# A two-layer trunk with a top-2-of-8 expert layer: routing on VectorE, an earlier one-hot matrix and hidden copy, and high parts first

## The chip, the cores and the metric

The kernel runs on 1 core of one Trainium2 chip. The metric is the device time of one execution in microseconds (us), as the median of several runs. Work is on five engines: TensorE (PE, its weight loads PEld), VectorE (DVE), ScalarE (ACT), GpSimd (POOL), and SyncE (SP), which issues most of the loads.

## The reference

Two layers for 256 tokens of width 1024 in float32. The first has two kinds of attention and a dense SwiGLU, the second has differential attention and the expert layer, which the change is about:

```python
def swiglu(x, w_gate, w_up, w_down):
    return jnp.dot(jax.nn.silu(jnp.dot(x, w_gate)) * jnp.dot(x, w_up), w_down)
...
def moe_swiglu(x, w_router, w_gate, w_up, w_down):
    ...
    logits = jnp.dot(xt, w_router).astype(jnp.float32)
    top_logit, top_e = lax.top_k(logits, TOP_K)
    gate = jax.nn.softmax(top_logit, axis=-1)
    ...
        return swiglu(xb, w_gate[e], w_up[e], w_down[e])
    ...
    y_rows = y_rows * row_w[:, None].astype(y_rows.dtype)
    out = jax.ops.segment_sum(y_rows, row_tok, num_segments=n_tok)
...
            x = layer_norm(ALPHA * x + ffn, o_ln2_g[i], o_ln2_b[i])
```

There are 8 experts of hidden width 3584, and `TOP_K` is 2. Only the pairs of token and expert that were chosen count, and no pair may be lost whatever the counts of the experts are.

## The kernel before

Attention and the dense parts take the first 430 us and are not touched. Behind them the eight experts run one after another at **places** 0 to 7 of an order that is found on the chip from the counts. At an even place stands a **large** expert (`expert`, 128 rows of tokens), at an odd one a **small** one (`small_expert`, 64 rows, `CAP`). Loops over pairs of places do 0 to 5 (`Fori(0, PAIRS - 1)` on each engine); places 6 and 7 are written out behind them. Tokens beyond a place's rows would be done in a further loop (`again=True`), which these inputs do not enter.

An expert has 42 **units** of weights, 128x2048 float32, 1 MB each, in the order `EXP_ORDER`: for each of seven chunks of the hidden width gate 0, gate 1, up 0, up 1, and down 0, down 1 of the chunk before. SyncE loads a unit into a ring `raw` of 14 slots as soon as the unit that was there has been split. ScalarE copies it to a rounded high part `whi` (L1315 in a large expert, L1640 in a small one), VectorE subtracts that for the low part `wlo` (`lo`, L1705), TensorE multiplies. Both parts have three buffers, and each iteration `j` of an expert splits unit `j + 3` (`SPLIT_AHEAD`). The tokens have a high and a low part too (`xth`, `xtl`). A large expert takes three products (L696 high x high, L697 high x low part of the weight, L698 low x high), 4 of each per unit. A small one has high and low tokens side by side in 128 columns, so 4 matmuls with `whi` (L1269; L1219 for down) and 4 with `wlo` (L1274; L1219) do, and it already waits for `hi_rdy` ahead of the first four, counts `hi_used` behind them, and waits for `lo_rdy` ahead of the rest.

The hidden part of a chunk of a small expert goes through a chain: ScalarE copies gate and up sums out of the banks (`evacuated`, L1604, L1605), TensorE adds the two halves while turning them (`sums`, L1210), ScalarE makes silu (L1609), VectorE the product (L2163), ScalarE the high part of it (`hidden_pair_hi`, L1613), VectorE the low part (`hidden_pair_lo`, L2169), and TensorE takes both for down. The order of each engine is written out by hand: what stands between which two splits is fixed by the `if` lines on `j`, `what`, `half` and `c`.

Ahead of the experts, VectorE finds each token's two experts and the place in each. GpSimd then finds the order of the experts, the row that each token has in `x_slots`, the gates and the row of each result (`route`, `picks`, L583 to L644: many tiny operations, each waiting for the one before through a semaphore), scatters the tokens to `x_slots` and gathers the rows for each next expert (L668). VectorE turns these rows (L2070 for a large next expert, L2078 for a small one) near the end of the expert (`ROWS_TURN`). Results of places 0 to 6 go to `y_rows`, and are picked by row at the end (`picked_sum`). The expert at place 7 is added through a one-hot matrix instead: VectorE makes it in place 7 at `j == 0` (`one_hot_last`, L2052), TensorE turns it at `j == 1` (`turn_onehot`, L1200), ScalarE copies it out at `j == 2`, and at `j == 6` ScalarE begins the sum with `acc = ALPHA * x` (L1630).

```python
1269  r = mm(bank[:, :], xth[:, kt, 0:P], as_half(whi, j)[:, i, :], start=kt == 0, stop=False)
1279  if j == 1 and last:
1280      pe.wait_ge(oh_rdy, 2)
1281      turn_onehot()
```

Of the kernel before, what the change touches and what calls it, by code (L numbers as in the profile page):

```python
# [136 lines left out]
def trunk(nc, x_in, w_dense, w_moe, cst, bias_cst, vec_rows, sinks, b_forget, lam_rows, subln, w_router, out):  # L137
    with ExitStack() as ctx:
# [372 lines left out]
        def _(pool):  # L511
# [34 lines left out]
            chained = [0]  # L546

            def link(r):

                chained[0] += 1  # L550
                r.then_inc(pool_self, 1)
                pool.wait_ge(pool_self, chained[0])

            cnt, key, rank, big, top, place, small, cap, row0, is_last, tmp8, not_last = r8
            first, both, pos = rt[3], rt[10], rt[11]
            second, over_cap, row, kept, product, gate_of = r16
            across, down8 = iota[:, 0:N_EXP].unsqueeze(1), iota[:, 0:N_EXP].unsqueeze(2)
            square = [P, N_EXP, N_EXP]

            def blocks(a):  # L560
                return a.unsqueeze(1).to_broadcast([P, TB, N_EXP])

            def experts(a):
                return a.unsqueeze(2).to_broadcast([P, TB, N_EXP])

            def fold(dst, t):

                link(pool.tensor_tensor(t[:, :, 0:4], t[:, :, 0:4], t[:, :, 4:8], ALU.add))
                link(pool.tensor_tensor(t[:, :, 0:2], t[:, :, 0:2], t[:, :, 2:4], ALU.add))
                link(pool.tensor_tensor(dst, t[:, :, 0:1], t[:, :, 1:2], ALU.add))  # L570

            def sum_to(dst, a, b):

                link(pool.tensor_tensor(product, a, b, ALU.mult))
                fold(dst.unsqueeze(2), product)

            def every_other(t, i):
                return t.rearrange("p (t i) -> p i t", i=2)[:, i, :]

            def route():  # L580

                pool.wait_ge(cnt_rdy, 1)
                link(pool.tensor_scalar(key, cnt, 16.0, None, ALU.mult))  # L583
                link(pool.tensor_tensor(key, key, con[:, C_KEY:C_KEY + N_EXP], ALU.add))
                link(pool.tensor_tensor(r64[0], key.unsqueeze(1).to_broadcast(square),
                                        key.unsqueeze(2).to_broadcast(square), ALU.subtract))
                link(pool.tensor_scalar(r64[0], r64[0], 0.5, None, ALU.is_gt))
                fold(rank.unsqueeze(2), r64[0])
                link(pool.tensor_scalar(big, rank, PAIRS - 1.5, None, ALU.is_gt))
                link(pool.tensor_scalar(top, rank, N_EXP - 1.5, None, ALU.is_gt))  # L590
                link(pool.tensor_tensor(small, big, top, ALU.subtract))
                link(pool.tensor_scalar(place, rank, 2.0, 2.0, ALU.mult, ALU.add))
                link(pool.tensor_scalar(tmp8, big, 1.0 - N_EXP, None, ALU.mult))
# [17 lines left out]
                for i, oh in enumerate((first, second)):  # L611
                    sum_to(r1[4], kept, oh)
                    r = pool.tensor_copy(every_other(x_to, i), r1[4])
                r.then_inc(x_to_rdy, 1)
# [1762 lines left out]
```

## Time and profile before

| what | us |
|---|---|
| median of 3 runs | 1387.47 (1387.28 to 1387.97) |
| the profiled execution | 1388.87 |
| its span | 1387.0 |
| TensorE busy | 1302.9 (94%) |
| VectorE busy | 1103.4 (80%) |
| ScalarE busy | 969.4 (70%) |
| GpSimd busy | 127.4 (9%) |

All times of rows are counted from the start of the span of one profiled execution. In a row of a timeline stand the start, the duration, the engine, the line of the program, the operation with its output and inputs, how many instructions were joined to one row (x4), and in brackets the idle time of the engine ahead of it with what ended it. In a row of groups stand the busy time, the mean ns of one instruction, the idle time ahead of them, and what ended it. In a row of time by stage stand the stretch, its length, the busy time of each engine, then the mean granted TensorE clock as a share of full speed, the DMA engines' busy share and the GB/s that they moved.

### The profile page before, as it was taken

To read this page: it belongs to the slowest core of one execution; us is meant where nothing else is said; L and a number is where in the kernel's file an instruction comes from. 1 tells how busy PE (TensorE), PEld (TensorE's weight loads), DVE (VectorE), ACT (ScalarE), POOL (GpSimd) and SP (SyncE) were. 2 spreads that over 40 slices of the span, in tenths; PEclk is the share of its full clock that TensorE was granted. 3 is DMA by queue.
4 is the path that set the end of the run, shared out by engine and by line. 5 is a ranking of instruction groups with operands and counts; after the bars stand their busy time and mean duration, and the time that the engine had idled before them with its cause. 6 is when DMAs were issued, how large, how long until landed. Compare 5 with 4: busy or idle time off the path is not lost.

```text
span 1387.0 us, 18320 instructions
## 1 busy us (share of the span) xinstructions
PE 1302.9 (94%) x6606; PEld 1072.6 (77%) x6606; DVE 1103.4 (80%) x980; ACT 969.4 (70%) x945; POOL 127.4 (9%) x156
## 2 busy tenths in 40 slices
PE   8999999999999997999899989899998989997985
PEld 8988888889888886776688866678876678886763
DVE  5647655575668886899888899988889999897896
ACT  6655444445666775888777798777788877777874
POOL 1200000000003994000000000000000000001000
PEclk9999999999999998999999999999999999998998
DMA  9925555545147999999999999999999999999950
GB/s 363 366 99 205 189 194 194 182 152 183 61 189 307 415 422 377 400 422 421 380 382 373 369 421 421 401 393 379 378 373 423 416 388 389 383 369 372 397 229 32
DMA packets 65185, 444.23 MB, mean 320 GB/s; under 512 B 7816, under 2 KB 8224, under 8 KB 13648
## 3 DMA queue, kind: packets, MB, share of 16 engines
q1 hardware_dynamic: 60336, 425.99, 78.3%
q0 software_dynamic: 4624, 17.03, 3.4%
q8 instruction: 59, 0.97, 0.3%
q14 instruction: 22, 0.18, 0.0%
q10 hardware_dynamic: 144, 0.07, 0.0%
HBM read 430.46 MB, written 12.59 MB: 319 GB/s over the span
## 4 chain that ended last, share of the span: by engine, by line
PE 64%; DVE 14%; issue 7%; POOL 6%; ACT 6%; DMA 2%; SPq 0%; DVEq 0%; ACTq 0%; POOLq 0%
PE ps L696 13%; PE ps L698 13%; PE ps L697 13%; DVE wlo L1705 10%; PE ps L760 6%; PE ps L1274 4%; PE ps L1269 4%; PE ps L761 3%; PE ps L1210 3%; ACT whi L1640 2%; PE ps L1219 1%; DMA raw<-w_dense 1%; ACT whi L1315 1%; ACT raw L1371 1%; PE ps L913 1%
## 5 line engine op out<-in xcount | busy, mean ns | idle before, releaser
L1705 DVE TENSOR_TENSOR wlo<-raw,whi 128x2048 fp32r<-128x2048 f32 x395 | 895.8, 2288 | 145.0 <-ACT whi L1315 136.5
L1315 ACT ACTIVATE whi<-raw 128x2048 fp32r<-128x2048 f32 x232 | 444.3, 1916 | 143.6 <-PE ps L698 136.4
L1640 ACT ACTIVATE whi<-raw 128x2048 fp32r<-128x2048 f32 x164 | 311.1, 1915 | 46.0 <-PE ps L1269 20.8
L696 PE MATMUL ps<-whi,xt 128*128 128x512 f32 (+1 forms) x616 | 243.2, 395 | 11.9 <-DVE wlo L1705 10.8
L698 PE MATMUL ps<-whi,xt 128*128 128x512 f32 (+1 forms) x616 | 239.4, 389 | 0.0
L697 PE MATMUL ps<-wlo,xt 128*128 128x512 f32 (+1 forms) x616 | 239.2, 388 | 0.0
L696 PEld LDWEIGHTS ps<-whi,xt 128*128 128x128 f32 x616 | 116.4, 189 | 37.2 <-DVE wlo L1705 12.6
L698 PEld LDWEIGHTS ps<-whi,xt 128*128 128x128 f32 x616 | 116.3, 189 | 24.2
L697 PEld LDWEIGHTS ps<-wlo,xt 128*128 128x128 f32 x616 | 116.5, 189 | 22.6
L1274 PE MATMUL ps<-wlo,xt 128*128 128x512 f32 x448 | 125.3, 402 | 9.0 <-DVE wlo L1705 6.8
L760 PE MATMUL ps<-xt,whi 128*128 128x512 f32 x352 | 124.7, 399 | 0.0
L1269 PE MATMUL ps<-whi,xt 128*128 128x512 f32 x448 | 124.6, 400 | 0.0
L1274 PEld LDWEIGHTS ps<-wlo,xt 128*128 128x128 f32 x448 | 82.1, 189 | 39.8 <-DVE wlo L1705 23.9
L696 PE MATMUL ps<-whi,hth 128*128 128x512 f32 x272 | 106.6, 392 | 0.5 <-DVE wlo L1705 0.5
L698 PE MATMUL ps<-whi,htl 128*128 128x512 f32 x272 | 106.0, 390 | 0.0
L697 PE MATMUL ps<-wlo,hth 128*128 128x512 f32 x272 | 105.9, 389 | 0.0
L761 PE MATMUL ps<-xt,wlo 128*128 128x256 f32 x352 | 98.8, 281 | 0.0
L1269 PEld LDWEIGHTS ps<-whi,xt 128*128 128x128 f32 x448 | 83.7, 191 | 17.1
L1219 PE MATMUL ps<-wlo,hth 128*128 128x512 f32 x192 | 58.6, 428 | 23.5 <-DVE wlo L1705 22.0
L760 PEld LDWEIGHTS ps<-xt,whi 128*128 128x128 f32 x352 | 66.1, 188 | 16.4
L1219 PEld LDWEIGHTS ps<-wlo,hth 128*128 128x128 f32 x192 | 33.7, 193 | 47.0 <-DVE wlo L1705 41.9
L668 POOL DMA_DIRECT2D biasb<-x_slots x28 | 15.3, 550 | 568.4 <-DVE ps L2070 331.3
(313 smaller groups left out, 1587.8 us busy)
## 6 DMA issues: line engine op xcount, KB each, us to landing
raw<-w_moe SPq DMA_DIRECT2D x336, 1024.0 KB, 8.2
raw<-w_dense SPq DMA_DIRECT2D x61, 1024.0 KB, 4.8
x_slots<-hth POOLq DMA_DIRECT2D x16, 256.0 KB, 12.0
raw<-vec_rows POOLq DMA_DIRECT2D x4, 1024.0 KB, 6.3
y_rows<-work SPq DMA_DIRECT2D x8, 512.0 KB, 8.6
raw<-w_dense SPq DMA_DIRECT2D x4, 512.0 KB, 6.9
biasb<-x_slots POOLq DMA_DIRECT2D x12, 128.0 KB, 7.2
x<-x_in SPq DMA_DIRECT2D x2, 512.0 KB, 5.5
```

The source lines that it names most:

```text
L696: mm(o, lh, rh, start=start, stop=False)
L697: mm(o, lh, rl, start=False, stop=False)
L698: return mm(o, ll, rh, start=False, stop=stop)
L760: mm(ps[bank + b][:, :], h[:, kt, c], xt[:, kt, :, :], start=kt == 0, stop=False)
L761: r = mm(ps[bank + b][:, 0:TOK], l[:, kt, c], xth[:, kt, :], start=False, stop=kt == KT - 1)
L1210: r = mm(ps[4][:, c0 + i * CAP:c0 + (i + 1) * CAP], src[:, i * P:(i + 1) * P], pair, start=True, stop=True)
L1219: return mm(ps[5 + nn][:, :], pair_of(c, 2 * half + r2), w, start=not low and c == 0 and half == 0 and r2 == 0, stop=low and c == EC - 1 a ...
L1269: r = mm(bank[:, :], xth[:, kt, 0:P], as_half(whi, j)[:, i, :], start=kt == 0, stop=False)
L1274: r = mm(bank[:, :], xth[:, kt, 0:P], as_half(wlo, j)[:, i, :], start=False, stop=kt == KT - 1)
L1315: A(unit(whi, j), raw[:, slot * UNIT:(slot + 1) * UNIT], ACT.Copy).then_inc(hi_rdy, 1)
L1640: A(unit(whi, j), raw[:, s * UNIT:(s + 1) * UNIT], ACT.Copy).then_inc(hi_rdy, 1)
L1705: dve.tensor_tensor(unit(wlo, j), raw[:, slot * UNIT:(slot + 1) * UNIT], unit(whi, j).bitcast(F32), ALU.subtract).then_inc(lo_rdy, 1)
```

## The change

It has four parts.

- Routing leaves GpSimd. VectorE does it in 13 steps (54 instructions), one behind each of 13 units of place 0 (`ROUTE_AT`). VectorE's loop is cut differently for this: place 0 stands alone, a loop runs twice over a small and a large expert (1 and 2, 3 and 4), and 5, 6 and 7 stand alone.
- The one-hot matrix for place 7 is made by VectorE behind place 5, turned by TensorE ahead of the first matmul of place 6, and copied out by ScalarE in place 6, which begins the sum `acc` there too, in two halves (`j` 8 and 14).
- In a small expert ScalarE's `hidden_pair_hi` stands one unit earlier, and for the last chunk both hidden parts stand one unit earlier on ScalarE and VectorE.
- A large expert does 8 matmuls with a unit's high part as soon as that is there, counts `hi_used`, waits for the low part, and does the 4 matmuls with it. ScalarE waits for `hi_used` and `lo_rdy` in place of `w_used`; VectorE waits for `w_used` itself.

```diff
+ROUTE_AT = (1, 2, 4, 5, 7, 8, 10, 13, 14, 16, 19, 22, 25)
...
 TensorE, expert
-                    pe.wait_ge(lo_rdy, e * PER_EXP + (N_DENSE + j + 1))
+                    pe.wait_ge(hi_rdy, e * PER_EXP + (N_DENSE + j + 1))
...
                         for i in range(4):
                             kt = 4 * half + i
-                            r = three(bank[:, :], xth[:, kt, 0:P], xtl[:, kt, 0:P], h[:, i, :], l[:, i, :],
-                                      kt == 0, kt == KT - 1)
+                            mm(bank[:, :], xth[:, kt, 0:P], h[:, i, :], start=kt == 0, stop=False)
+                            r = mm(bank[:, :], xtl[:, kt, 0:P], h[:, i, :], start=False, stop=False)
+                        r.then_inc(hi_used, 1)
+                        pe.wait_ge(lo_rdy, e * PER_EXP + (N_DENSE + j + 1))
+                        for i in range(4):
+                            kt = 4 * half + i
+                            r = mm(bank[:, :], xth[:, kt, 0:P], l[:, i, :], start=False, stop=kt == KT - 1)
                     r.then_inc(w_used, 1)
...
 TensorE, small_expert
-                    if j == 1 and last:
-                        pe.wait_ge(oh_rdy, 2)
-                        turn_onehot()
...
+            pe.wait_ge(oh_rdy, 2)
+            turn_onehot()
             expert(N_EXP - 2)
             small_expert(N_EXP - 1, PAIRS - 1, True)
...
 ScalarE, expert
+                    if before_last and j == 5:
+                        act.wait_ge(oht_ps, 1)
+                        A(ohot_t[:, :], ps[7][:, 0:256], ACT.Copy).then_inc(oht_rdy, 1)
+                    if before_last and j in (8, 14):
+                        tb = (8, 14).index(j)
+                        A(acc[:, tb, :], x[:, tb, :], ACT.Copy, scale=ALPHA).then_inc(acc_rdy, 1)
...
-                    hi(e * (16 * (PER_EXP // SLOTS)) + 16 * n, e * PER_EXP + (N_DENSE + j + 1), j, s)
+                    act.wait_ge(hi_used, e * PER_EXP + (j - 1 if again else j + 1))
+                    act.wait_ge(lo_rdy, e * PER_EXP + (N_DENSE + j + 1))
+                    hi(e * (16 * (PER_EXP // SLOTS)) + 16 * n, None, j, s)
...
 ScalarE, small_expert
-                    if j == 6 and last:
-                        A(acc[:, :, :], x[:, :, :], ACT.Copy, scale=ALPHA).then_inc(acc_rdy, 1)
...
-                    if (what, half) == ("up", 0) and c:
+                    if (what, half) == ("gate", 1) and c:
                         hidden_pair_hi(c - 1)
                     if j == PER_EXP - 4:
                         silu(EC - 1)
+                        hidden_pair_hi(EC - 1)
                     if j == PER_EXP - 3:
-                        hidden_pair_hi(EC - 1)
...
 VectorE
+            def route(step):
+
+                if step == 0:
+                    link(dve.scalar_tensor_tensor(out=key, in0=cnt, scalar=16.0, in1=con[:, C_KEY:C_KEY + N_EXP],
+                                                  op0=ALU.mult, op1=ALU.add))
+                    link(dve.tensor_tensor(r64[0], key.unsqueeze(1).to_broadcast(square),
+                                           key.unsqueeze(2).to_broadcast(square), ALU.is_gt))
+                    link(dve.tensor_reduce(rank, r64[0], AX_X, ALU.add))
...
+            def expert(e, again=False, first=False):
                 for j, (what, c, half) in enumerate(EXP_ORDER):
+                    if first and j in ROUTE_AT:
+                        route(ROUTE_AT.index(j))
...
+                    dve.wait_ge(w_used, e * PER_EXP + (N_DENSE + j + 1))
                     lo(e * PER_EXP + (N_DENSE + j + SPLIT_AHEAD + 1), j, moe_slot(j + SPLIT_AHEAD)[0])
...
                     if j == PER_EXP - 4:
                         product(EC - 1)
-                    if j == PER_EXP - 3:
                         hidden_pair_lo(EC - 1)
...
-                    if j == 0 and last:
-                        one_hot_last()
...
-            with dve.Fori(0, PAIRS - 1) as n:
-                expert(n * 2)
+            expert(0, first=True)
+            with dve.Fori(0, PAIRS - 2) as n:
                 small_expert(n * 2 + 1, n)
+                expert(n * 2 + 2)
+            small_expert(N_EXP - 3, PAIRS - 2)
+            one_hot_last()
             expert(N_EXP - 2)
             small_expert(N_EXP - 1, PAIRS - 1, True)
```

How rows move is shown at three places; `hth` and `xt` are the hidden parts, `htmp` the hidden part before its split, `work` the one-hot matrix or the second half of the sums.

ScalarE, one chunk of place 7; before, the copy L1613 stands behind two splits:

```order
L1609 ACTIVATE htmp<-ps 128x256
L1640 ACTIVATE whi<-raw 128x2048 x2
L1613 ACTIVATE hth<-htmp 128x4x64
L1640 ACTIVATE whi<-raw 128x2048
L1604 ACTIVATE htmp<-ps 128x512
```

and now (the same operations have the lines L1525, L1554, L1529 and L1520):

```order
L1525 ACTIVATE htmp<-ps 128x256
L1554 ACTIVATE whi<-raw 128x2048
L1529 ACTIVATE hth<-htmp 128x4x64
L1554 ACTIVATE whi<-raw 128x2048 x2
L1520 ACTIVATE htmp<-ps 128x512
```

One split has moved from ahead of the copy to behind it.

TensorE, the turning of the one-hot matrix; before, at the start of place 7, behind its second unit:

```order
L1269 MATMUL ps<-whi,xt 128x512 x4
L1274 MATMUL ps<-wlo,xt 128x512 x4
L1269 MATMUL ps<-whi,xt 128x512 x4
L1274 MATMUL ps<-wlo,xt 128x512 x4
L1200 MATMUL ps<-con,work 128x128 x2
L1269 MATMUL ps<-whi,xt 128x512 x4
```

and now, behind the loop that ends with place 5, ahead of the first unit of place 6:

```order
L1192 COMPARE_AND_BRANCH
L1109 MATMUL ps<-con,work 128x128 x2
L1082 MATMUL ps<-whi,xt 128x512
L1083 MATMUL ps<-whi,xt 128x512
L1082 MATMUL ps<-whi,xt 128x512
L1083 MATMUL ps<-whi,xt 128x512
L1082 MATMUL ps<-whi,xt 128x512
L1083 MATMUL ps<-whi,xt 128x512
L1082 MATMUL ps<-whi,xt 128x512
L1083 MATMUL ps<-whi,xt 128x512
L1088 MATMUL ps<-wlo,xt 128x512 x4
```

The two transposes have moved ahead by one expert; behind them a unit of the large expert shows its new order, eight with the high part and four with the low one.

VectorE, end of place 5 and start of place 6, now (L1616 is the split, L2160 the product, L2166 the hidden low part, L1971 the gathered rows, L2185 the output, L1962 the one-hot matrix):

```order
L2160 TENSOR_TENSOR htmp<-htmp,ps 128x256
L2166 TENSOR_TENSOR xt<-htmp,xt 128x4x64
L1616 TENSOR_TENSOR wlo<-raw,whi 128x2048 x2
L1971 TENSOR_TENSOR xt<-ps,xt 128x4x128 x2
L1616 TENSOR_TENSOR wlo<-raw,whi 128x2048
L2185 TENSOR_TENSOR work<-ps,work 64x512 x2
L1616 TENSOR_TENSOR wlo<-raw,whi 128x2048
L1962 TENSOR_SCALAR work<-con,posm 128x128 x2
L1616 TENSOR_TENSOR wlo<-raw,whi 128x2048 x4
```

The hidden low part stands directly behind the product, ahead of the split of unit 41, and the one-hot matrix behind the third split for place 6.

## Rows read from the trace of the kernel before

**Rows 1.** Time by stage, one stretch for each place from 0 to 7 (columns in line one)
```profile
core 0: us, PE busy (x) PEld busy (x) DVE busy (x) ACT busy (x) POOL busy (x), PEclk, DMA share, GB/s
435.90:564.80 128.90, 120.45 (x533) 99.30 (x534) 105.53 (x65) 87.73 (x59) 90.08 (x94) 0.96 1.01 408
564.80:676.00 111.20, 98.44 (x449) 74.42 (x447) 102.43 (x62) 92.90 (x76) 2.12 (x4) 0.98 1.01 410
676.00:793.80 117.80, 117.77 (x533) 97.49 (x534) 104.30 (x61) 87.97 (x58) 2.19 (x4) 1.00 0.98 372
...
1250.30:1374.00 123.70, 104.10 (x455) 79.17 (x453) 103.98 (x70) 92.18 (x77) 6.46 (x5) 0.93 0.70 276
```

**Rows 2.** Groups of VectorE in place 1
```profile
L2169 DVE TENSOR_TENSOR hth<-htmp,hth 128x256 fp32r<-128x256 f32 x6 | 2.6, 425 | 6.7 <-ACT hth L1613 6.7
```

**Rows 3.** Timeline of VectorE, place 1: start, duration, instruction, idle before and releaser
```profile
609.89 0.41 DVE L2163 TENSOR_TENSOR htmp<-htmp,ps 128x256 f32<-128x256 f32 x1
610.22 2.28 DVE L1705 TENSOR_TENSOR wlo<-raw,whi 128x2048 fp32r<-128x2048 f32 x1
613.76 0.42 DVE L2169 TENSOR_TENSOR hth<-htmp,hth 128x256 fp32r<-128x256 f32 x1 [1.25 <-ACT hth L1613]
```

**Rows 4.** Timeline of ScalarE, same stretch
```profile
609.67 3.76 ACT L1640 ACTIVATE whi<-raw 128x2048 fp32r<-128x2048 f32 x2 [0.68 <-PE ps L1269]
613.33 0.40 ACT L1613 ACTIVATE hth<-htmp 128x256 fp32r<-128x256 f32 x1
```

**Rows 5.** Timeline of TensorE, end of place 1 and start of place 2
```profile
669.40 1.50 PE L1219 MATMUL ps<-whi,xt 128*128 128x512 f32 x4 [2.52 <-DVE xt L2169]
670.70 1.91 PE L1219 MATMUL ps<-wlo,xt 128*128 128x512 f32 x4
672.40 1.58 PE L1219 MATMUL ps<-whi,xt 128*128 128x512 f32 x4
...
676.03 0.50 PE L696 MATMUL ps<-whi,xt 128*128 128x512 f32 x1 [1.12 <-DVE wlo L1705]
```

**Rows 6.** Timeline of VectorE, end of place 1
```profile
666.30 0.41 DVE L2163 TENSOR_TENSOR htmp<-htmp,ps 128x256 f32<-128x256 f32 x1
...
668.84 0.42 DVE L2169 TENSOR_TENSOR xt<-htmp,xt 128x256 fp32r<-128x256 f32 x1
```

**Rows 7.** Timeline of VectorE, end of place 5
```profile
1126.58 0.42 DVE L2169 TENSOR_TENSOR xt<-htmp,xt 128x256 fp32r<-128x256 f32 x1
...
1135.68 4.49 DVE L1705 TENSOR_TENSOR wlo<-raw,whi 128x2048 fp32r<-128x2048 f32 x2 [1.01 <-ACT whi L1640]
```

**Rows 8.** Timeline of TensorE, start of place 6
```profile
1132.48 0.40 PE L696 MATMUL ps<-whi,xt 128*128 128x512 f32 x1
```

**Rows 9.** Timeline of TensorE, place 0, the matmul behind its longest wait
```profile
545.42 0.79 PE L696 MATMUL ps<-whi,xt 128*128 128x512 f32 x1 [8.44 <-DVE wlo L1705]
```

**Rows 10.** Time by stage, the stretch behind that wait (columns as in rows 1)
```profile
540.30:550.50 10.20, 5.08 (x12) 4.01 (x13) 7.89 (x5) 0.00 (x0) 2.21 (x4) 0.50 1.01 350
```

**Rows 11.** Timeline of GpSimd, place 0
```profile
533.80 2.31 POOL L668 DMA_DIRECT2D biasb<-x_slots  x4 [0.43 <-POOL flag L644]
```

**Rows 12.** Groups of VectorE in place 0
```profile
L2078 DVE STREAM_TRANSPOSE ps<-biasb 128x512 f32<-128x512 f32 x1 | 0.7, 727 | 9.7 <-DMA biasb<-x_slots 9.7
```

**Rows 13.** Timeline of VectorE, a small operation of the router
```profile
427.67 0.23 DVE L2010 TENSOR_SCALAR biasb<-ps,biasb 128x8 f32<-128x8 f32 x1
```

**Rows 14.** Timeline of TensorE, start of place 7
```profile
1258.40 0.69 PE L1200 MATMUL ps<-con,work 128*128 128x128 f32 x2 [4.28 <-DVE work L2052]
```

**Rows 15.** Groups of VectorE in place 7
```profile
L1705 DVE TENSOR_TENSOR wlo<-raw,whi 128x2048 fp32r<-128x2048 f32 x40 | 90.0, 2286 | 4.9 <-ACT whi L1640 3.4 <-ACT whi L1315 1.2
...
L2163 DVE TENSOR_TENSOR htmp<-htmp,ps 128x256 f32<-128x256 f32 x7 | 2.9, 418 | 2.1 <-ACT htmp L1609 2.0
L2169 DVE TENSOR_TENSOR hth<-htmp,hth 128x256 fp32r<-128x256 f32 x6 | 2.5, 423 | 7.4 <-ACT hth L1613 7.4
```

**Rows 16.** Time by stage, three chunks of place 1 (columns as in rows 1)
```profile
601.10:646.70 45.60, 41.52 (x192) 31.46 (x192) 41.88 (x25) 38.67 (x31) 0.00 (x0) 1.00 1.01 421
```

More of the change, by code:

```diff
@@ L544, in gather_rows @@
                                         bounds_check=TOK - 1, oob_is_err=False).then_inc(ga_in, 16)
[L546 to L593, printed above, removed]
-                link(pool.tensor_tensor(place, place, tmp8, ALU.add))
-                link(pool.tensor_scalar(tmp8, top, -1.0 - N_EXP, None, ALU.mult))
-                link(pool.tensor_tensor(place, place, tmp8, ALU.add))
-                link(pool.tensor_tensor(r64[0], place.unsqueeze(1).to_broadcast(square),
-                                        down8.to_broadcast(square), ALU.subtract))
-                link(pool.tensor_scalar(r64[0], r64[0], 0.0, None, ALU.is_equal))
-                link(pool.tensor_tensor(r64[0], r64[0], across.to_broadcast(square), ALU.mult))
-                fold(tmp8.unsqueeze(2), r64[0])
-                pool.tensor_copy(order, tmp8).then_inc(order_rdy, 1)
-                link(pool.tensor_scalar(cap, small, 1.0 * CAP - P, 1.0 * P, ALU.mult, ALU.add))
-                link(pool.tensor_scalar(row0, place, 1.0 * P, -1.0, ALU.mult, ALU.add))
-                link(pool.tensor_tensor(over_cap, pos, blocks(cap), ALU.subtract))
-                link(pool.tensor_scalar(over_cap, over_cap, 0.5, None, ALU.is_gt))
-                link(pool.tensor_tensor(row, pos, blocks(row0), ALU.add))
-                link(pool.tensor_scalar(kept, over_cap, 4096.0, None, ALU.mult))
-                link(pool.tensor_tensor(kept, kept, row, ALU.add))
-                link(pool.tensor_tensor(second, both, first, ALU.subtract))
[L611 to L614, printed above, removed]
@@ L1151, in hidden_t, with down_hi, down_lo @@
                     r.then_inc(m_tr, 1)
[L1153 removed]
+                def down_hi(c, half, j, r2, n):
                     hh, hl = expert_hidden(c, 2 * half + r2)
[L1155 to L1157 removed]
+                    w = as_rows(whi, j)[:, r2, n * 512:n * 512 + 512]
+                    mm(ps[5 + n][:, :], hh, w, start=c == 0 and half == 0 and r2 == 0, stop=False)
+                    return mm(ps[5 + n][:, :], hl, w, start=False, stop=False)
+                def down_lo(c, half, j, r2, n):
+                    w = as_rows(wlo, j)[:, r2, n * 512:n * 512 + 512]
+                    return mm(ps[5 + n][:, :], expert_hidden(c, 2 * half + r2)[0], w, start=False,
+                              stop=c == EC - 1 and half == 1 and r2 == 1)
                 for j, (what, c, half) in enumerate(EXP_ORDER):
@@ L2125, in picked_sum, with blocks, sum_to @@
                                               op0=ALU.mult, op1=ALU.add))
-            def expert(e, again=False):
+            cnt, key, rank, big, top, place, cap, row0, is_last, not_last, tmp8 = r8[0:11]
+            second, over_cap, row, kept, product = r16[0:5]
+            across, down8 = iota[:, 0:N_EXP].unsqueeze(1), iota[:, 0:N_EXP].unsqueeze(2)
+            square = [P, N_EXP, N_EXP]
+            def blocks(a):
+                return a.unsqueeze(1).to_broadcast([P, TB, N_EXP])
+            def sum_to(dst, a, b):
+                link(dve.tensor_tensor(product, a, b, ALU.mult))
+                link(dve.tensor_reduce(dst, product, AX_X, ALU.add))
```

126 lines of the change are left out of this document (73 added, 53 removed).

## The prediction

> **What bounds the kernel now.** First I read the time by stage. Experts run one after another, at places 0 to 7; the even places are large (128 places, 12 matmuls 128x512 per 1 MB unit), the odd ones small (8 per unit), each with 42 units. In the large ones TensorE never stops: 117.77 us busy of 117.80 at place 2 [rows 1]. In the small ones it is busy 98.44 of 111.20 us, VectorE 102.43 [rows 1]. Three stretches stand out: place 0 lasts 128.9 us where place 2 lasts 117.8, and place 7 lasts 123.7 at a mean granted clock of 0.93, where place 1 lasts 111.2 at 0.98. So the large experts are bound by TensorE, the small ones by VectorE (42 splits of 2.28 us [rows 3]), and the ends of the sequence have waits of their own.
>
> The second view is what VectorE waits for in a small expert: 6.7 us before the six `hidden_pair_lo` (L2169), all on ScalarE's copy L1613 [rows 2]. The timelines show one chunk: VectorE ends its product at 610.30, splits one unit until 612.50, and then stands 1.25 us until the copy L1613 is there [rows 3]. That copy ran only at 613.33, behind two splits of 3.76 us that began at 609.67 [rows 4]. Its input was ready at 610.30; only ScalarE's order holds it.
>
> **The change, part by part.** The parts that every small expert sees come first.
>
> *Hidden copy one unit earlier.* It now stands behind the first of the two splits (3.76 us for both, so 1.9 for one), starts at about 611.5 and ends at 611.9; VectorE asks for it at 612.4. The wait goes: 6.7 us, and 4 x 0.08 us, since without a wait one instruction starts 0.08 before the end of the last (610.22 against 610.30 [rows 3]): 7.0 us per small expert. ScalarE gains no work. The cover is 0.5 us; were it gone, some of the wait would come back.
>
> At the end of the expert, hidden lower part and last split change places on VectorE. TensorE now waits 2.52 us there until 669.40 and then runs at half the granted clock, four matmuls in 1.70 us (670.70 to 672.40), where at the full clock they would take half of it, 0.21 us less for each [rows 5]. New order: product ends at 666.71 [rows 6], ScalarE's copy (0.40) at about 667.2, lower part (0.42) at 667.65 instead of 669.26, then the splits of unit 41 (until 669.9) and of the next expert's first unit (672.1). TensorE waits under 1 us, which I take as too little to lower its clock, ends at about 671.4 and can begin the next expert at 672.8, not at 676.03: 3.2 us. So places 1 and 3 give 10.2 us each (bounds 7.5 to 11). If the clock does fall, 9 matmuls cost 1.9 us each time; if the edge of TensorE's loop shows again as it may in the 1.12 us before 676.03 [rows 5], 1.1 us.
>
> *The one-hot matrix for the last expert.* It moves from place 7 to the border of places 5 and 6. VectorE makes it behind its third split for place 6, and TensorE waits for it ahead of its first matmul. Behind the hidden lower part (its end moved by the same 1.6 us, from 1127.0 to 1125.4 [rows 7]) stand: splits of 2.28 less 0.08 us for unit 41 and for new units 0, 1 and 2, gathering 1.28 and output 1.28, one-hot about 0.4: 1125.4 + 4 x 2.2 + 2.6 + 0.4 = 1137.2. In the trace the last of these splits starts at 1135.68 [rows 7] and so ends at 1137.9, which bounds it within 1 us. With two transposes TensorE starts place 6 at 1137.6 on this scale, where it started at 1132.48 before [rows 8]; against 7.05 us saved in the chunks of place 5 that is 1.95 us earlier. But TensorE stands for some 8 us there. The same length of wait, 8.44 us at place 0, was followed by a granted clock of one half [rows 9, 10], 1.2 of 2.4 GHz, for 12 matmuls; with the two transposes and the first matmul, which started late as well, I take 2.9 us. Places 5 and 6 together thus lose 0.9 us (bounds -3 if the clock holds and VectorE is a split earlier, +3 if the clock stays low for twice as long). The three ScalarE copies that come into place 6 lie beside TensorE; ScalarE is busy 87.97 us of 117.8 in such an expert [rows 1]: 0, at most 1 us.
>
> *Routing on VectorE.* GpSimd's chain of small operations ended at 533.8, when its gather of rows for place 1 went out [rows 11]. VectorE stood 9.7 us ahead of its transpose L2078 for those rows [rows 12], hence the 8.44 us of TensorE, with 12 matmuls at half clock behind it (2.5 us): place 0 would last 128.9 - 8.4 - 2.5 = 118.0 without it. On VectorE such an operation takes 0.2 us (0.23 for the sample) [rows 13]. 54 of them are 11.3 us, put behind 13 units from the second to the twenty-sixth (the addresses for the rows by the ninth unit, 24 units before VectorE asks for them). VectorE has 105.53 busy of 128.9 in place 0 [rows 1], so about 117 of 118: nearly full. In a large expert VectorE's spare time is (117.8 - 104.3) / 42 = 0.32 us per unit (place 2 [rows 1]), 8 us in the first 25 units, against 11.3: short by some 3 us, and splits run up to three units ahead. I take 1 us of waits (bounds 0 to 4): place 0 lasts 118.8, a gain of 10.1 us.
>
> *Place 7.* There the waits of VectorE are larger, since TensorE's 4.28 us stop for the one-hot and its low clock [rows 14] and ScalarE's copy of `acc` ahead of a split delay it: 4.9 + 2.1 + 7.4 us before splits, products and lower parts [rows 15]. All but the 1.2 us at its start go, 13.2 us, and at the end the same exchange as elsewhere gives 2.4 us (I take less than 3.2, since no next expert follows): 15.6 us (bounds 9 to 18).
>
> *High part first in the large experts*, with ScalarE waiting for the high-part reads and VectorE now for all. TensorE does the same 12 matmuls per unit and never waits inside: 0. It can only help where a lower split is late by less than the 8 first matmuls, as for unit 2 of a new expert (bounds 0 to -1 us).
>
> VectorE's loop now closes from place 2 to place 3 instead of from places 1 and 3. No row shows a cost of that edge, and I take 0 (bounds 0 to 1.1 us, the gap of TensorE at its own edge [rows 5]). The Trainium skill ("Runtime: NRT & Kernel Launch", section "Instruction fetch mechanics") says that a taken branch out of the fetched window stalls the engine for a fetch. TensorE's 1.12 us at its loop edge, and no idle time at 1132.48 where its loop is left, agree with it [rows 5, 8]; by the rule VectorE would pay about as much once, and the time below would be 1343.4.
>
> **The sum.** -10.1 - 2 x 10.2 + 0.9 - 15.6 = -45.2 us. The profiled execution took 1388.87 us (span 1387.0), so 1343.7 by it; the median of the runs is 1.40 us lower, so 1342.3. Bounds: -11, -22, -3, -18, -1 give 1332 to 1333; -7, -15, +4, -11, 0 give 1358.
>
> **Rivals.**
> A. *ScalarE takes the place of the wait.* The copy's cover is 0.5 us, and ScalarE is busy 92.90 us [rows 1] of what would be 101, more than any other engine but VectorE. If only half of the chunk gains come, places 1, 3, 5 lose 3.5 each and place 7 about 4: 1357. For it: the silu ahead of the copy waits for TensorE, which has waits of its own. Against it: the copy now needs one split of 1.9 us to be through, while VectorE splits for 2.2 us.
>
> B. *Transfers bind the small experts.* 42 units are 44.04 MB in 101 us, 436 GB/s; the small chunks already run at 421 GB/s with the queues full [rows 16]. At 421 a small expert takes at least 104.6 us: 3.6 x 4 = 14 us more, 1357. Against it: the ring holds 14 units, and the large experts move only 372 GB/s [rows 1], so the ring fills there; it must give 1.4 units per small expert. A pair needs 88.1 MB, 209 us of 219. The Trainium skill's "HBM Reference", section "Specifications (TRN2)", puts a core streaming alone at about 425 GB/s; by that this rival's bound would be 103.6 us each and the time 1353.
>
> C. *Slower: the clock does not come back in place 6.* After the wait for the one-hot, TensorE runs a large expert with no slack. If its granted clock stayed at half for all of it, 504 matmuls x 0.21 = 106 us more: 1448. It decides from 45.2 / 0.21 = 215 matmuls on. Against it: after the 8.44 us at place 0 the granted clock was 0.50 over ten microseconds [rows 10], and 0.96 over the expert [rows 1].
>
> D. *High part first does nothing.* This is my forecast for that part.
>
> **Chances.** Forecast (1333 to 1350) 0.75, A 0.13, B 0.08, C 0.03, anything else 0.01. The range from 1333 to 1357 takes in A, B and the bounds. A measurement of this kernel can tell 0.2% (2.8 us) from no change; of the cases only C and part of "else" reach that on the slow side: faster 0.95, same 0.02, slower 0.03.
>
> **What will show it.** Right, if places 1 and 3 last about 101 us with no VectorE wait on the hidden copy; place 0 about 119 us with no 8 us hole; TensorE stands some 8 us ahead of place 6 on the one-hot, then half clock for 3 us; place 7 has a granted clock near 1.00. Wrong, if splits in the small experts wait for loads (B), if VectorE waits for ScalarE elsewhere (A), if TensorE waits in place 0 for splits by more than 4 us, or if half clock shows at new places.

## The result, and the profile after

The changed kernel takes 1364.09 us (median of 4 runs, 1363.81 to 1364.36) against 1387.38 for the kernel before: 0.9834 of it, interval 0.9817 to 0.9851, or 23.3 us less. The forecast was 1342, with a range from 1333 to 1357. The profiled execution has a span of 1362.0 us, 25.0 less than before.

Time by stage in the changed kernel, one stretch for each place from 0 to 7, as in [rows 1] (the last ends with the last matmuls of place 7):

```profile
core 0: us, PE busy (x) PEld busy (x) DVE busy (x) ACT busy (x) POOL busy (x), PEclk, DMA share, GB/s
434.88:553.13 118.25, 118.01 (x532) 97.38 (x533) 111.84 (x117) 87.62 (x59) 13.32 (x12) 1.00 1.01 408
553.13:657.45 104.32, 95.28 (x450) 73.77 (x448) 102.43 (x63) 93.20 (x77) 2.12 (x4) 0.99 1.01 416
657.45:777.51 120.06, 120.06 (x532) 99.10 (x533) 103.59 (x60) 85.95 (x56) 2.19 (x4) 0.98 1.01 413
777.51:881.77 104.26, 95.24 (x449) 73.77 (x448) 102.36 (x63) 93.20 (x77) 2.12 (x4) 1.00 1.01 416
881.77:1002.26 120.49, 120.49 (x532) 99.42 (x533) 103.58 (x60) 85.94 (x56) 2.19 (x4) 0.98 1.01 404
1002.26:1109.84 107.58, 95.57 (x451) 74.10 (x450) 105.30 (x66) 93.20 (x77) 2.12 (x4) 0.98 1.01 407
1109.84:1229.05 119.21, 119.21 (x535) 98.50 (x533) 101.05 (x58) 87.77 (x59) 0.00 (x0) 0.99 0.99 384
1229.05:1345.00 115.95, 96.98 (x441) 73.94 (x440) 100.93 (x64) 88.14 (x73) 37.32 (x5) 0.94 0.73 291
```

From these starts, and those of the trace of before (435.9, 564.8, 676.0, 793.8, 904.8, 1022.5, 1132.5, 1250.3), the change of each term:

| stretch | before | after | difference | forecast |
|---|---|---|---|---|
| ahead of place 0 | 435.9 | 434.9 | -1.0 | 0 |
| place 0 | 128.9 | 118.25 | -10.7 | -10.1 |
| places 1 and 3 | 222.2 | 208.6 | -13.6 | -20.4 |
| places 2 and 4 | 235.5 | 240.55 | +5.1 | 0 |
| places 5 and 6 | 227.8 | 226.8 | -1.0 | +0.9 |
| place 7 to the end of the span | 136.7 | 132.95 | -3.8 | -15.6 |

Three rows miss by much: the two that meet at the border from a small to a large expert (places 1 to 2 and 3 to 4), 11.9 us together, and place 7, 11.8 us.

**The border.** VectorE's groups in place 1 of the changed kernel show no wait left on the hidden copy inside the expert (L2166, against 6.7 us in [rows 2]), and 0.5 us at its end:

```profile
L2166 DVE TENSOR_TENSOR hth<-htmp,hth 128x256 fp32r<-128x256 f32 x6 | 2.5, 414 | 0.0
...
L2166 DVE TENSOR_TENSOR xt<-htmp,xt 128x256 fp32r<-128x256 f32 x1 | 0.4, 424 | 0.5 <-ACT xt L1529 0.5
```

But the timeline of TensorE at the end of place 1, and then that of VectorE, show a new hole:

```profile
648.95 1.15 PE L1128 MATMUL ps<-whi,xt 128*128 128x512 f32 x4 [0.90 <-DVE xt L2166]
...
651.75 1.07 PE L1128 MATMUL ps<-wlo,xt 128*128 128x512 f32 x4
657.45 0.79 PE L1082 MATMUL ps<-whi,xt 128*128 128x512 f32 x1 [4.63 <-issue]
```

```profile
648.72 4.49 DVE L1616 TENSOR_TENSOR wlo<-raw,whi 128x2048 fp32r<-128x2048 f32 x2
653.13 1.28 DVE L1971 TENSOR_TENSOR xt<-ps,xt 128x512 fp32r<-128x512 f32 x2
```

The last matmuls of place 1 end at 652.8. The split of the next unit is there at 653.2 and the tokens at 654.4. TensorE starts only at 657.45, and its 4.63 us are put down to "issue", that is to nothing that the profile shows. It lies at the point where TensorE's loop jumps back. The stretch from 655.5 to 662.3 then runs at a granted clock of 0.50, as this row of time by stage shows:

```profile
655.50:662.30 6.80, 4.85 (x11) 3.80 (x12) 4.50 (x4) 1.22 (x2) 0.00 (x0) 0.50 1.01 416
```

Places 2 and 4 pay 2.3 and 2.8 us for it. The same hole of 4.63 us stands ahead of place 4.

**Places 5 and 6.** TensorE and VectorE where the one-hot matrix is made:

```profile
1100.81 1.07 PE L1128 MATMUL ps<-wlo,xt 128*128 128x512 f32 x4
1109.50 0.69 PE L1109 MATMUL ps<-con,work 128*128 128x128 f32 x2 [7.62 <-DVE work L1962]
```

```profile
1106.78 2.27 DVE L1616 TENSOR_TENSOR wlo<-raw,whi 128x2048 fp32r<-128x2048 f32 x1
1108.98 0.47 DVE L1962 TENSOR_SCALAR work<-con,posm 128x128 f32<-128x128 f32 x2
```

This is the wait of the forecast (some 8 us), with a granted clock of 0.50 behind it.

**Place 7.** Four gathers of result rows on GpSimd, with which `picked_sum` begins, VectorE beside them, and TensorE behind it:

```profile
1247.30 10.90 POOL L569 DMA_INDIRECT biasb<-y_rows,mx  x1 [157.70 <-issue]
1258.50 13.52 POOL L569 DMA_INDIRECT biasb<-y_rows,mx  x1 [0.30 <-issue]
1272.33 11.32 POOL L569 DMA_INDIRECT biasb<-y_rows,mx  x1 [0.30 <-issue]
1283.95 1.00 POOL L569 DMA_INDIRECT work<-y_rows,mx  x1 [0.30 <-issue]
```

```profile
1257.14 0.41 DVE L2160 TENSOR_TENSOR htmp<-htmp,ps 128x256 f32<-128x256 f32 x1
...
1271.02 0.41 DVE L2160 TENSOR_TENSOR htmp<-htmp,ps 128x256 f32<-128x256 f32 x1
...
1273.88 8.89 DVE L1616 TENSOR_TENSOR wlo<-raw,whi 128x2048 fp32r<-128x2048 f32 x4
1295.14 0.75 DVE L2034 SCALAR_TENSOR_TENSOR acc<-biasb,rec,acc 128x512 f32<-128x512 f32 x1 [12.37 <-DMA work<-y_rows,mx]
```

```profile
1298.28 2.07 PE L1183 MATMUL ps<-wlo,xt 128*128 128x512 f32 x4 [11.91 <-DVE wlo L1616]
```

In the kernel before the four took 1.13, 2.77, 0.99 and 0.99 us, from 1268.94 to 1275.73, and nothing waited for them. They ran around two stretches in which VectorE stood idle, 1268.55 to 1269.63 and 1272.25 to 1276.10:

```profile
1269.63 0.42 DVE L2163 TENSOR_TENSOR htmp<-htmp,ps 128x256 f32<-128x256 f32 x1 [1.08 <-ACT htmp L1609]
1269.97 2.28 DVE L1705 TENSOR_TENSOR wlo<-raw,whi 128x2048 fp32r<-128x2048 f32 x1
1276.10 0.43 DVE L2169 TENSOR_TENSOR hth<-htmp,hth 128x256 fp32r<-128x256 f32 x1 [3.85 <-ACT hth L1613]
```

In the changed kernel VectorE has no such idle stretch there, and the first three take 11 to 13.5 us. The first ends at 1258.20, 1.06 us after VectorE's product started (1257.14), the second at 1272.02, 1.00 us after the next product (1271.02), the third at 1283.65, 0.88 us after VectorE stopped (1282.77), and the fourth, with VectorE idle, takes 1.00. VectorE stands 12.37 us ahead of its first sum, TensorE 11.91.

### The profile page after: what moved, and what is told of

Same layout as the page of the kernel before. It is cut to its first block, busy times and chain, and to the rows that moved or that the text cites. A ratio compares the mean times of both kernels' runs of the same rounds, so it can differ in the third digit from the quotient of the medians.

```text
span 1362.0 us, 18540 instructions
## 1 busy us (share of the span) xinstructions
PE 1294.5 (95%) x6606; PEld 1071.3 (79%) x6606; DVE 1106.8 (81%) x1032; ACT 962.8 (71%) x946; POOL 81.5 (6%) x74
## 4 chain that ended last, share of the span: by engine, by line
PE 66%; DVE 17%; issue 8%; ACT 5%; DMA 2%; POOL 2%; SPq 0%; DVEq 0%; ACTq 0%; POOLq 0%
DVE wlo L1616 11%; PE ps L1082 7%; PE ps L1083 7%; PE ps L1088 7%; PE ps L655 6%; PE ps L591 4%; PE ps L593 4%; PE ps L592 4%; PE ps L1051 4%; PE ps L1052 4%; PE ps L1056 4%; PE ps L1183 3%; PE ps L656 3%; PE ps L1178 2%; POOL biasb L569 2%
## 5 line engine op out<-in xcount | busy, mean ns | idle before, releaser
L1616 DVE TENSOR_TENSOR wlo<-raw,whi 128x2048 fp32r<-128x2048 f32 x395 | 894.1, 2286 | 144.1 <-ACT whi L1223 143.4
L1554 ACT ACTIVATE whi<-raw 128x2048 fp32r<-128x2048 f32 x164 | 306.1, 1910 | 18.3 <-PE ps L1178 16.6
L1082 PE MATMUL ps<-whi,xt 128*128 128x512 f32 x448 | 180.4, 403 | 9.4 <-issue 9.3
L1083 PE MATMUL ps<-whi,xt 128*128 128x512 f32 x448 | 177.4, 396 | 0.0
L1183 PE MATMUL ps<-wlo,xt 128*128 128x512 f32 x448 | 126.7, 405 | 21.2 <-DVE wlo L1616 18.7
L1183 PEld LDWEIGHTS ps<-wlo,xt 128*128 128x128 f32 x448 | 82.1, 190 | 53.4 <-DVE wlo L1616 38.0
L1178 PE MATMUL ps<-whi,xt 128*128 128x512 f32 x448 | 123.5, 398 | 0.0
L1088 PE MATMUL ps<-wlo,xt 128*128 128x512 f32 x448 | 121.4, 393 | 0.0
L1082 PEld LDWEIGHTS ps<-whi,xt 128*128 128x128 f32 x448 | 86.0, 192 | 27.8 <-issue 10.4
L1083 PEld LDWEIGHTS ps<-whi,xt 128*128 128x128 f32 x448 | 86.0, 192 | 17.4
L1088 PEld LDWEIGHTS ps<-wlo,xt 128*128 128x128 f32 x448 | 85.2, 190 | 18.2
L656 PE MATMUL ps<-xt,wlo 128*128 128x256 f32 x352 | 98.6, 280 | 0.0
L1178 PEld LDWEIGHTS ps<-whi,xt 128*128 128x128 f32 x448 | 82.9, 189 | 16.9
L1051 PE MATMUL ps<-whi,hth 128*128 128x512 f32 x192 | 75.2, 392 | 0.2 <-DVE htl L2025 0.2
L1052 PE MATMUL ps<-whi,htl 128*128 128x512 f32 x192 | 74.7, 389 | 0.0
L591 PE MATMUL ps<-xt,whi 128*128 128x256 f32 x232 | 66.4, 286 | 0.9 <-DVE wlo L1616 0.9
L656 PEld LDWEIGHTS ps<-xt,wlo 128*128 128x128 f32 x352 | 66.4, 189 | 0.4
L592 PE MATMUL ps<-xt,whi 128*128 128x256 f32 x232 | 65.6, 283 | 0.0
L593 PE MATMUL ps<-xt,wlo 128*128 128x256 f32 x232 | 65.6, 283 | 0.0
```

Source lines behind the costliest of these rows:

```text
L656: r = mm(ps[bank + b][:, 0:TOK], l[:, kt, c], xth[:, kt, :], start=False, stop=kt == KT - 1)
L1051: mm(ps[5 + n][:, :], hh, w, start=c == 0 and half == 0 and r2 == 0, stop=False)
L1052: return mm(ps[5 + n][:, :], hl, w, start=False, stop=False)
L1082: mm(bank[:, :], xth[:, kt, 0:P], h[:, i, :], start=kt == 0, stop=False)
L1083: r = mm(bank[:, :], xtl[:, kt, 0:P], h[:, i, :], start=False, stop=False)
L1088: r = mm(bank[:, :], xth[:, kt, 0:P], l[:, i, :], start=False, stop=kt == KT - 1)
```

## The experiments

All medians are of 4 runs (10 for the eighth), with the ratio to the kernel before that ran beside them and its 95% interval. In experiments 1 to 4 the kernel before beside them ran from 1381.5 to 1388.4 us, which makes their intervals some 3.6 us wide on each side; the runs of each changed kernel lie within 2.5 us of each other.

**1. TensorE's loop written out.** In the changed kernel:

```diff
-            with pe.Fori(0, PAIRS - 1) as n:
+            for n in range(PAIRS - 1):
```

> The changed kernel with TensorE's loop over places 0 to 5 written out. Theory F (TensorE's jump back from place 1 to 2 and from 3 to 4 costs a fetch of some 6.4 us from its last wait on, of which 4.63 us show as idle time that nothing released, and half clock follows): both gaps and the half clock behind them go, places 2 and 4 last 117.8 us again, 2 x (4.6 + 2.5) = 14 us less: about 1350. Rival (TensorE waits there for rows or for a split, and the trace does not show it): same as the changed kernel, 1364.

1352.30 us (0.9758, 0.9732 to 0.9783), 11.8 less than the changed kernel. Places 1 and 2, time by stage, and the first matmul of place 2:

```profile
552.49:653.22 100.73, 95.29 (x450) 73.75 (x448) 98.79 (x60) 91.23 (x76) 2.12 (x4) 1.00 1.01 415
653.22:771.00 117.78, 117.78 (x532) 97.37 (x533) 106.70 (x63) 87.68 (x58) 2.19 (x4) 1.00 1.01 412
```

```profile
653.22 0.50 PE L1082 MATMUL ps<-whi,xt 128*128 128x512 f32 x1 [1.03 <-DVE xt L1971]
```

Both holes and the low clock behind them are gone, and place 1 lasts 100.73 us, near the 101 of the forecast. In all 12 us and not 14: the gap that is left, about 1 us, is a real wait for VectorE, and in place 7 the stop of TensorE behind the gathers is 1 us longer (12.92 us). The rival, a wait that the trace does not show, falls: only the loop was changed.

**2. The one-hot matrix turned later.** In the changed kernel, TensorE's part moves behind the fifth unit of place 6:

```diff
+                    if j == 4 and before_last:
+                        pe.wait_ge(oh_rdy, 2)
+                        turn_onehot()
...
-            pe.wait_ge(oh_rdy, 2)
-            turn_onehot()
-            expert(N_EXP - 2)
+            expert(N_EXP - 2, before_last=True)
```

> The changed kernel with the turning of the one-hot matrix behind the fifth unit of place 6 and not ahead of its first. Theory (the 7.62 us at the start of place 6 are the wait for the one-hot alone): the stop and the half clock behind it go, 9 to 10 us less: about 1354.5. Rival (the first splits for place 6 end no earlier, so TensorE waits for them in its place): 0 to 5 us less, with waits for splits at units 1 to 3 of place 6.

1355.48 us (0.9777, 0.9752 to 0.9803), 8.6 less. Place 6 starts at 1102.97 with a gap of 1.00 us and lasts 118.0 us, with no wait at its first units. The wait was for the one-hot matrix alone: place 5 is 6.9 us shorter, and place 6 another 1.2 without the low clock.

**3. Pauses between VectorE's splits.** In the changed kernel, behind 14 splits of place 7:

```diff
                             lo(e * PER_EXP + (N_DENSE + j + SPLIT_AHEAD + 1), j, s)
+                        if last and 5 <= j < 19:
+                            link(dve.memset(lam[:, 0:1], 0.0))
```

> The changed kernel with a memset of one column behind 14 of VectorE's splits in place 7 (it adds work, some 0.2 us each, 3 us in all). Theory P (GpSimd's four gathers of result rows get on only where VectorE does not run a split, so that runs of splits hold each up by 11 to 13 us): the gathers take 1 to 3 us each, are done before 1265, VectorE does not wait for them, the 11.9 us stop and the low clock behind it go: 1348 to 1355. Rival Q (the gathers are slow because the loads fill the DMA queues): still 11 us each, the stop stays: 1364 to 1367.

1353.41 us (0.9767, 0.9741 to 0.9793), 10.7 less, although VectorE has more to do. GpSimd's gathers, and VectorE beside them:

```profile
1247.71 1.85 POOL L569 DMA_INDIRECT biasb<-y_rows,mx  x1 [157.90 <-issue]
1249.87 1.99 POOL L569 DMA_INDIRECT biasb<-y_rows,mx  x1 [0.30 <-issue]
1252.16 1.99 POOL L569 DMA_INDIRECT biasb<-y_rows,mx  x1 [0.31 <-issue]
1254.46 2.04 POOL L569 DMA_INDIRECT work<-y_rows,mx  x1 [0.30 <-issue]
```

```profile
1248.53 0.06 DVE L2199 MEMSET lam<- 128x1 f32 x1
1248.64 2.29 DVE L1616 TENSOR_TENSOR wlo<-raw,whi 128x2048 fp32r<-128x2048 f32 x1
1250.88 0.06 DVE L2199 MEMSET lam<- 128x1 f32 x1
```

Each gather now ends about 1 us behind the start of a memset (1249.56 behind 1248.53, 1251.86 behind 1250.88), one for each split: 2 us instead of 13.5. The loads ran as before (424 GB/s from 1247 to 1257, against 427 in the changed kernel), so the rival that the DMA queues are full falls: theory P stands. A pause costs 2.35 us from memset to memset against 2.20 from split to split.

**4. The sums of picked rows later.** In the changed kernel:

```diff
-PICK_AT = (21, 22, 24, 26, 27, 28, 30, 32)
+PICK_AT = (34, 35, 36, 37, 38, 39, 40, 41)
```

> The changed kernel with the eight sums of picked rows at the last eight units of place 7. Theory P: VectorE never stops for the gathers, each still takes 11 to 14 us and ends within 1.5 us behind one of VectorE's products (every 13.9 us), the last near 1299; without the stop and the low clock 12 to 16 us less: 1348 to 1352. Rival Q: the gathers end at other times, at their own pace of 11 us, also with no stop. If the rows come later than the sums ask, the stop is back at the end.

1349.20 us (0.9736, 0.9710 to 0.9763), 14.9 less. Nothing stops VectorE in the gathers here; they take their time and end at its products:

```profile
1244.56 12.02 POOL L569 DMA_INDIRECT biasb<-y_rows,mx  x1 [156.48 <-issue]
1256.88 13.52 POOL L569 DMA_INDIRECT biasb<-y_rows,mx  x1 [0.30 <-issue]
1270.70 13.52 POOL L569 DMA_INDIRECT biasb<-y_rows,mx  x1 [0.30 <-issue]
1284.53 13.57 POOL L569 DMA_INDIRECT work<-y_rows,mx  x1 [0.30 <-issue]
```

```profile
1255.51 0.41 DVE L2160 TENSOR_TENSOR htmp<-htmp,ps 128x256 f32<-128x256 f32 x1
...
1258.04 0.41 DVE L2166 TENSOR_TENSOR hth<-htmp,hth 128x256 fp32r<-128x256 f32 x1
1258.38 11.09 DVE L1616 TENSOR_TENSOR wlo<-raw,whi 128x2048 fp32r<-128x2048 f32 x5
1269.39 0.41 DVE L2160 TENSOR_TENSOR htmp<-htmp,ps 128x256 f32<-128x256 f32 x1
```

The ends are 1256.58 and 1270.40, both 1.0 us after a product starts. The product is the one instruction of the chunk that takes an operand out of a bank of sums; the splits and the hidden low part (L2166, at 1258.04) take both operands out of SBUF, and no gather ended beside those here. The sums then press on the end of the place: TensorE waits 3.29 us for the last hidden part.

**5 and 6. The three mended together.** The loop written out and the later turn, with 8 memsets (5), or without them and with the sums at units 32 to 39 (6):

```diff
+                        if last and 6 <= j < 14:
+                            link(dve.memset(lam[:, 0:1], 0.0))
```

```diff
-PICK_AT = (21, 22, 24, 26, 27, 28, 30, 32)
+PICK_AT = (32, 33, 34, 35, 36, 37, 38, 39)
```

> The changed kernel with TensorE's loop written out, the one-hot matrix turned behind the fifth unit of place 6, and a memset behind 8 of VectorE's splits in place 7. If the three losses are independent: 1364.1 - 11.8 - 8.6 - 10.7, and 6 memsets fewer (0.2 us each): 1332. If one hides behind another, 1340 or more.

> As the one before, without memsets and with the eight sums of picked rows at units 32 to 39 of place 7. Independent: 1364.1 - 11.8 - 8.6 - 14.9 = 1328.8, some 1 us less if the 3.3 us stop at the end of the run with late sums shrinks as they end two units earlier. The gathers still take 10 to 13.6 us each.

1331.91 us (0.9610, 0.9594 to 0.9626) and 1330.51 us (0.9597, 0.9581 to 0.9613). The first came out at its sum of 1332; the second 1.7 us over its own, with 3.26 us of TensorE's wait for the last hidden part still there. So the three losses add up, to within 2 us. Without them the kernel is some 12 us faster than the forecast of 1342; 8.6 of these are what the wait for the one-hot matrix costs (experiment 2), which the forecast had counted in.

**7. The large experts as before.** In the changed kernel, TensorE's unit of a large expert is again one wait and `three`, and ScalarE waits for `w_used`:

```diff
-                    pe.wait_ge(hi_rdy, e * PER_EXP + (N_DENSE + j + 1))
+                    pe.wait_ge(lo_rdy, e * PER_EXP + (N_DENSE + j + 1))
...
+                            r = three(bank[:, :], xth[:, kt, 0:P], xtl[:, kt, 0:P], h[:, i, :], l[:, i, :],
+                                      kt == 0, kt == KT - 1)
```

> The changed kernel with the large experts as before: TensorE waits for the low part ahead of a unit, and multiplies high, low, high in turn; ScalarE waits for the whole unit. Theory (TensorE bounds the large experts): same, 1363 to 1366, places 0 and 6 within 0.5 us of the changed kernel's. Rival (the high part first gives the large experts something): over 1367.

1364.18 us (0.9840, 0.9824 to 0.9857): no difference. Place 6 lasts 119.23 us against 119.21; only place 0, where VectorE is nearly full, shows 119.10 against 118.25, which is over the 0.5 us that was expected.

**8. The kernel before with its loop written out.** The edit of the first experiment, in the kernel before.

> The kernel before with TensorE's loop over places 0 to 5 written out. Theory F (the fetch at the jump runs from TensorE's last wait in place 1, and the kernel before hid it behind the last 16 matmuls at half clock): only the 1.1 us idle before places 2 and 4 go: about 1385. Rival (each jump costs 4.6 us wherever it stands): about 1373 to 1378.

1383.81 us (0.9972, 0.9962 to 0.9981), 3.6 less. Place 1 lasts 109.93 us against 111.20 [rows 1]. Place 3 is 1.0 us shorter. The jump cost the kernel before some 1.0 to 1.3 us a time, not 4.6.

The traces also show the program itself being loaded. The DMA queue q8, of the kind "instruction", moves blocks of 16 KB (59 blocks with 0.97 MB in the whole execution), in straight code one in 20 to 45 us. In the kernels with the loop a block goes at each jump back, out of this rhythm: in the changed kernel at 654.7 and 879.1 us, in the one before at 673.3 and 902.1, in each case 2.7 to 2.8 us ahead of the first matmul of the next expert. With TensorE's loop written out (experiment 1 and this one) no block goes between the last wait for the hidden part and that matmul.

**9. The hidden copy alone.** In the kernel before, ScalarE's and VectorE's edit of the small experts and nothing else:

```diff
-                    if (what, half) == ("up", 0) and c:
+                    if (what, half) == ("gate", 1) and c:
                         hidden_pair_hi(c - 1)
                     if j == PER_EXP - 4:
                         silu(EC - 1)
+                        hidden_pair_hi(EC - 1)
                     if j == PER_EXP - 3:
-                        hidden_pair_hi(EC - 1)
...
                     if j == PER_EXP - 4:
                         product(EC - 1)
-                    if j == PER_EXP - 3:
                         hidden_pair_lo(EC - 1)
```

> The kernel before with the hidden copy one unit earlier and the exchange at the end of a small expert alone. If this part carries the gain of the small experts by itself: place 1 lasts about 104.3 us as in the changed kernel (11.5 less, and 4.6 of idle at TensorE's jump more), place 3 the same, place 2 and 4 some 2.5 more for the half clock, place 5 (no jump behind it) 100.7, places 0 and 6 as before (128.9, 117.8). Place 7 keeps its stop for the one-hot of 4.3 us; whether GpSimd's gathers find pauses of VectorE there is open: 0 to 10 us less. 1387.4 - 7 + 2.5 - 7 + 2.5 - 9.5 = 1369 less that: 1359 to 1369.

1360.05 us (0.9804, 0.9787 to 0.9820), 28.2 less than the kernel before beside it, inside the range that was expected. The whole change took 23.3 off; the two intervals overlap by 0.0003. Time by stage of places 1 and 7, GpSimd's gathers, and VectorE beside them:

```profile
563.28:667.52 104.24, 95.27 (x450) 73.77 (x448) 102.43 (x63) 93.19 (x77) 2.12 (x4) 0.99 1.01 412
1231.13:1345.00 113.87, 99.08 (x457) 75.68 (x455) 104.29 (x72) 91.36 (x77) 9.48 (x5) 0.99 0.73 295
```

```profile
1249.04 1.13 POOL L674 DMA_INDIRECT biasb<-y_rows,mx  x1 [149.75 <-issue]
1250.48 2.19 POOL L674 DMA_INDIRECT biasb<-y_rows,mx  x1 [0.30 <-issue]
1252.97 2.54 POOL L674 DMA_INDIRECT biasb<-y_rows,mx  x1 [0.30 <-issue]
1255.81 3.05 POOL L674 DMA_INDIRECT work<-y_rows,mx  x1 [0.30 <-issue]
```

```profile
1249.15 0.42 DVE L2163 TENSOR_TENSOR htmp<-htmp,ps 128x256 f32<-128x256 f32 x1 [0.96 <-ACT htmp L1609]
...
1252.02 0.43 DVE L2169 TENSOR_TENSOR hth<-htmp,hth 128x256 fp32r<-128x256 f32 x1 [0.25 <-ACT hth L1613]
...
1255.70 4.49 DVE L1705 TENSOR_TENSOR wlo<-raw,whi 128x2048 fp32r<-128x2048 f32 x2 [1.06 <-ACT whi L1640]
```

The hole at the jump is there (4.57 us), so it comes with this part and not with the longer code of the large experts. In place 7, where the one-hot matrix and the `acc` copy still stand, VectorE has pauses of 0.25 to 1.06 us while the gathers run. The first gather ends 1.0 us behind the start of a product, the second and third 0.9 us behind the start of a pause. The fourth ends at 1258.86, in the middle of a run of splits without a pause (1255.70 on); it is the one gather of all the runs that does so, and why stays open. Place 7 to the end takes 125.9 us (1231.1 to 1357.0), against 136.7 before and 132.95 in the whole change. That it was the move of the one-hot matrix and of the `acc` copy that closed the pauses is read from the rows; no run moves them alone.

**10. Five memsets.** As the fifth experiment, with the pauses at units 10 to 14 only.

```diff
-                        if last and 6 <= j < 14:
+                        if last and 10 <= j < 15:
```

> The loop written out, the one-hot turned in place 6, and only five memsets, behind the splits at units 10 to 14 of place 7, where the gathers ran in the kernel with eight. If a gather needs one pause each: as that kernel less 3 x 0.2 us, 1331.3, gathers 2 to 3 us each. If the pauses miss a gather, it takes over 10 us and the stop at the first sum is back in part: 1333 to 1340.

1331.87 us (0.9597, 0.9581 to 0.9613): the gathers take 4.61, 2.18, 2.33 and 2.04 us, with no stop at the first sum. Against the kernel with eight nothing was gained; three memsets are too little to tell.

## Why the prediction was right or wrong, step by step

- **What bounds the kernel: right.** Large experts last 117.78 us where nothing disturbs them, small ones 100.7, the 101 of the forecast.
- **Hidden copy one unit earlier: right inside the expert.** The waits went whole. The cover held, so rival A got nothing. Rival B puts a small expert at 104.6 us or more, and place 1 of the changed kernel lasted 104.32; that this was not B shows in experiment 1, where it lasts 100.73 at 415 GB/s.
- **The end of a small expert: the step that failed first.** The sum has 10.2 us each for places 1 and 3, and nothing for the edge of TensorE's loop; as a condition it gives "if the edge of TensorE's loop shows again as it may in the 1.12 us before 676.03 [rows 5], 1.1 us". Places 1 and 3 gave 6.8 each. The edge showed as 4.63 us of idle time, 3.6 more than the 1.0 us that is left without the loop: the prediction read a remainder as the whole. In the kernel before, TensorE's last wait in place 1 ended with the hidden low part at 669.26, and the next expert began 6.77 us later, 5.6 us of which its last 16 matmuls filled, about nine of them at half the clock. In the changed kernel the last thing that TensorE waits for is the split of unit 41, done at 651.0 by my reading of the two joined splits above, and the next expert began 6.45 us later; the matmuls still to do, at full clock, fill 1.8 us of that, until 652.8. So the price is some 6.5 us from the last wait on, an estimate from these two cases, and the faster end of the expert took away its cover. Experiments 1, 8 and 9 show that the loop is the place (with it 4.6 us, without it 1.0, which is a wait for VectorE) and that the kernel before hid most of it. The block of program that moves at each jump (experiment 8) says that the idle time is the loading of code; that TensorE waits for just this block is inferred, as no row names the block as what released it. The Trainium skill's rule ("Runtime: NRT & Kernel Launch", section "Instruction fetch mechanics"), that a taken branch out of the fetched window stalls the engine, fits TensorE's loop. The prediction priced it for VectorE's loop, where no stop shows: at its jump, from place 2 to 3, VectorE waits 1.42 us for ScalarE, and 1.35 us at the same point from place 6 to 7, where nothing jumps.
- **"TensorE waits under 1 us": right for that wait** (0.90), but with the 4.63 us behind it the granted clock fell to 0.50 after all: +2.3 and +2.8 us in places 2 and 4, where 0 was said, with 1.9 as the price if it fell.
- **One-hot between places 5 and 6: right.** 7.62 us against 8 expected, 1.4 us of low clock against 2.9, together -1.0 us against +0.9. By experiment 2 it was a choice and no need: 8.6 us.
- **Routing on VectorE: right.** Place 0 took 118.25 us against 118.8. VectorE is busy 111.84 us there; its wait ahead of the rows' transpose is 0.
- **Place 7: the step that failed second, "All but the 1.2 us at its start go, 13.2 us".** They went, but 3.8 us were gained and not 15.6, because the gathers of result rows were not in the sum. In the kernel before they fell into the pauses that the change removes; now 12.37 us of VectorE's wait and a granted clock of 0.94 stand in their place. The prediction asks what ScalarE and TensorE would be late with once VectorE no longer stood, but not what GpSimd would. The Trainium skill ("SBUF — State Buffer", section "SBUF: two separate sides") says that a VectorE instruction with two SBUF inputs and a GpSimd instruction that reads SBUF lock each other out of a shared pair of ports; for a DMA that GpSimd issues, it says that the descriptors wait while VectorE runs in a two-port mode. The traces agree on who is blocked (1.00 us with VectorE idle, 13.52 beside it); they show neither the lock nor the descriptors, so by which of these a gather is held is not shown. By the page the lock lasts one instruction, here 2.3 us; in the changed kernel three of the four gathers were held over runs of four or five splits, some 11 us, until a product or a pause came, and the measurement decides.
- **High part first: right, 0** (experiment 7).
- **Rival C** did not come: places 2, 4 and 6 end with mean granted clocks of 0.98, 0.98 and 0.99.
- **The range and the chances.** None of the rivals A, B and C came, but the case "anything else", which had 0.01. One of the signs of being wrong did show, half clock at new places. The upper end of the sum takes 11 us for place 7 where its own paragraph gives 9; with 9 it would have been 1360, still short of 1364.

## What to carry to other kernels

When a stall is removed, ask what else ran in it: work on another engine that nothing waits for now, here GpSimd's gathers, may have lived in its pauses, and a gap of 1 us at a loop's edge may be the visible rest of 6. Small things then pay: a loop written out, a wait put five units later, or eight sums put later were 11.8, 8.6 and 14.9 us, and all three give 1330.5 us, 4.0% less than before. Cut a change into its parts on the chip: one of the four parts alone was some 4 us faster than all four together.

## What was not expected of the hardware

- GpSimd's gather of 128 rows took 1.00 us with VectorE idle, about 2 us with a memset of 0.06 us between VectorE's splits, and up to 13.57 us beside splits without a pause (with one exception, of 3.05 us, in experiment 9).
- TensorE's jump back over 982 matmuls (533 and 449 in [rows 1]) cost about 6.5 us from its last wait to its next matmul, of which the matmuls still to do hid 1.8 to 5.6 us. A 16 KB block on a DMA queue of the kind "instruction" went 2.7 to 2.8 us ahead of that matmul. VectorE's loop showed no such stop.
